# Six of eight column blocks of the gate maps as seven half products, and the norm's multiplication on GpSimd

### What does this kernel compute?

```
u = rmsnorm(h, norm_mix_g)                      # D_MODEL 1024
z = u @ w_in                                    # q, k, v, pz, and the gates ga, gp (1024 columns each)
a = dilated_attention(q, k, v)                  # 256 wide
p = pooled(pz)                                  # 768 wide
merged = sigmoid(ga) * (a @ w_att_out) + sigmoid(gp) * (p @ w_pool_out)
h = h + merged @ w_out
m = rmsnorm(h, norm_mlp_g)
h = h + square(relu(m @ w_mlp_in)) @ w_mlp_out
y = rmsnorm(h, norm_final_g)
```

### What does the change do?

For column blocks 2 to 7 the gate maps run in six steps (three pairs of column blocks, two halves of the tokens). In each, both gates are computed from quarters of `uT` and of the weights by seven products of half depth, with ScalarE and VectorE carrying partial sums between PSUM banks, and the attention and pool maps stand between the products. Sums of the gates' weights (`gate_sums`) and of the tokens (`u_sum`) are made by VectorE ahead. The preparation of the MLP's weights goes in 16 pieces over four buffers, in place of 8 over two; `wo` and some rows of `h` are loaded at other points; GpSimd makes `hb`.

```diff
-NPREP = 8
-PREP_AT = (7, 8, 12, 13, 17, 18, 22, 23)
+NPREP = 16
...
+def gate_banks(n):
+    return {"a": ((0, 1), (2, 3))[n % 2], "e": ((2, 3), (0, 1))[n % 2], "d": (4, 5), "b": (6, 7)}
+
+
+GATE_PARTS = {"11": (0, 0), "12": (1, 0), "21": (0, 1), "22": (1, 1)}
+GATE_ORDER = (("p1", "M11", "W11", "a", True), ("x", "S3", "T3", "d", True), ("v", "S2", "T2", "b", False),
+              ("p2", "M12", "W21", "a", False), ("u", "S1", "T1", "b", False), "11", ("y", "M22", "T4", "d", False),
+              "22", ("w", "S4", "W22", "b", False), "21", "12")
+MAP_BANKS = {"11": "e", "22": "a", "21": "e", "12": "a"}
+GATE_STEPS = 6
+
+PREP_AT = {("it", 2): (0, 1), ("it", 3): (2, 3), ("it", 7): (4, 5), (1, "v"): (6, 7), (2, "v"): (8, 9), (2, "11"): (10,),
+           (3, "v"): (11,), (3, "11"): (12,), (3, "21"): (13,), (4, "v"): (14,), (4, "11"): (15,)}
+
+GSUM_AT = {("it", 2): ((1, 0), (1, 1)), ("it", 6): ((2, 0),), (1, "11"): ((2, 1),), (2, "12"): ((3, 0),), (3, "11"): ((3, 1),)}
+USUM_AT = {("it", 4): ((0, "S1"), (0, "S2")), ("it", 5): ((0, "S4"),), ("it", 6): ((0, "S3"),), (0, "v"): ((1, "S1"), (1, "S2")),
+           (0, "11"): ((1, "S4"),), (0, "21"): ((1, "S3"),)}
+PREP_BUF = (0, 1, 2, 3, 0, 1, 2, 3, 0, 1, 2, 0, 1, 2, 0, 1)
...
+    for n in range(GATE_STEPS):
+        bank = gate_banks(n)
+        for item in GATE_ORDER:
+            for x in range(2):
+                if isinstance(item, str):
+                    B.fill(("gm", n, item, x), bank[MAP_BANKS[item]][x], "dve")
+                    continue
+                name = item[0]
+                if name == "v":
+                    B.put(("gput_b", n, x), bank["b"][x])
+                B.fill(("gq", n, name, x), bank[item[3]][x], "dve" if name == "u" else "act", name not in ("p1", "v"))
+                if name == "v":
+                    B.put(("gput_d", n, x), bank["d"][x])
...
+        prep = [V(o, 7 * KB, BF16, "p (s n) -> p s n", s=7) for o in (112, 119, 168, 160)]
...
+        GS = [V(80 + 2 * i, 2 * KB) for i in range(8)]
+        G_SLOT = {"11": 0, "21": 2, "12": 4, "22": 6}
+
+        def quarters(m, t0, sums):
+
+            out = {"M%d%d" % (T + 1, k + 1): m[:, 4 * k:4 * k + 4, t0 + 512 * T:t0 + 512 * T + 512] for T in range(2) for k in range(2)}
+            out["S3"] = out["M21"]
+            out["S1"], out["S2"], out["S4"] = sums
+            return out
+
+        UP = [quarters(uT, 1024 * Tp, [V(180 + 12 * Tp + 4 * i, 4 * KB, BF16, "p (k t) -> p k t", k=4) for i in range(3)])
+              for Tp in range(2)]
+        WG = {}
+        for jp in range(1, 4):
+            for x, gate in enumerate(("ga", "gp")):
+                w = w_at["%s%d" % (gate, jp)]
+                homes = ((178, 179, 204), (205, 206, 142)) if jp == 2 else ((140, 141, 54), (55, 176, 177))
+                parts = {"W%d%d" % (k + 1, n + 1): w[:, 4 * k:4 * k + 4, 128 * n:128 * n + 128] for k in range(2) for n in range(2)}
+                parts["T3"] = parts["W12"]
+                for o, name in zip(homes[x], ("T1", "T2", "T4")):
+                    parts[name] = V(o, KB, BF16, "p (k n) -> p k n", k=4)
+                WG[jp, x] = parts
...
-            for j in range(8):
+            for j in range(2):
...
+            for n in range(GATE_STEPS):
+                jp, Tp = 1 + n // 2, n % 2
+                for item in GATE_ORDER:
+                    if isinstance(item, str):
+                        c, t = GATE_PARTS[item]
+                        j, T = 2 * jp + c, 2 * Tp + t
+                        es_, ts = slice(j * 128, (j + 1) * 128), slice(T * 512, (T + 1) * 512)
+                        dense(pe, ("gm", n, item, 0), [(wat[:, kc, es_], aT[:, kc, ts]) for kc in range(2)])
+                        dense(pe, ("gm", n, item, 1), [(Wc[:, m, es_], pooled[:, m, ts]) for m in range(6)])
+                        continue
+                    name, mp, wp, _, opens = item
+                    if name == "p1" and Tp == 0:
+                        loaded(pe, "ga%d" % jp)
+                        loaded(pe, "gp%d" % jp)
+                    if name == "x":
+                        if jp == 1:
+                            pe.wait_ge(usum_done, 4 * (Tp + 1))
+                        if Tp == 0:
+                            pe.wait_ge(gsum_done, 8 * jp)
+                    for x in range(2):
+                        key = ("gq", n, name, x)
+                        if name == "p2":
+                            emptied(pe, [("gput_b", n, x)])
+                        if name == "u":
+                            emptied(pe, [("gput_d", n, x)])
+                        o = claim(pe, key)[:, 0:512]
+                        for kc in range(4):
+                            inst = pe.matmul(o, lhsT=WG[jp, x][wp][:, kc, :], rhs=UP[Tp][mp][:, kc, :],
+                                             start=opens and kc == 0, stop=kc == 3, skip_group_check=True)
+                        inst.then_inc(ps_full[at[key][0]], 1)
...
-                if s % 4 == 0:
-                    pe.wait_ge(merged_done, 4 * 7 + s // 4 + 1)
+                if s % 8 == 0:
+                    pe.wait_ge(merged_done, 28 + s // 2)
...
-            for it in range(32):
+            for it in range(8):
...
+            def gate_buffer_left(n, i):
+
+                act.wait_ge(merged_done, 8 + 4 * (n - 1) + i if n else 8)
+
+            def sigmoids(n, name, part):
+                for x in range(2):
+                    key = ("gq", n, name, x)
+                    act.activation(out=GS[G_SLOT[part] + x], in_=w512(full(act, key)), func=AF.Sigmoid).then_inc(ps_done[at[key][0]], 1)
+
+            for n in range(GATE_STEPS):
+                for x in range(2):
+                    key = ("gput_b", n, x)
+                    full(act, ("gq", n, "p1", x))
+                    ps = claim(act, key)
+                    act.activation(out=ps[:, 0:512], in_=w512(psf[at["gq", n, "p1", x][0]]), func=AF.Copy).then_inc(ps_done[at[key][0]], 1)
+                gate_buffer_left(n, 2)
+                for x in range(2):
+                    key = ("gq", n, "x", x)
+                    act.activation(out=GS[6 + x], in_=w512(full(act, key)), func=AF.Copy).then_inc(ps_done[at[key][0]], 1)
+                sigmoids(n, "p2", "11")
+                for x in range(2):
+                    emptied(act, [("gq", n, "u", x)])
+                    act.activation(out=GS[6 + x], in_=GS[6 + x], func=AF.Sigmoid).then_inc(sig22_done, 1)
+                gate_buffer_left(n, 3)
+                sigmoids(n, "y", "21")
+                gate_buffer_left(n, 4)
+                sigmoids(n, "w", "12")
...
+            def u_sum(Tp, name):
+
+                n = 4 * Tp + ("S1", "S2", "S4", "S3").index(name)
+                out, in0, in1, op = {"S1": ("S1", "M21", "M22", ALU.add), "S2": ("S2", "S1", "M11", ALU.subtract),
+                                     "S4": ("S4", "M12", "S2", ALU.subtract), "S3": ("S3", "M11", "M21", ALU.subtract)}[name]
+                if name in ("S2", "S4"):
+                    dve.wait_ge(usum_done, n)
+                dve.tensor_tensor(out=UP[Tp][out], in0=UP[Tp][in0], in1=UP[Tp][in1], op=op).then_inc(usum_done, 1)
+
+            def gate_sums(jp, x):
+
+                n = 8 * (jp - 1) + 4 * x
+                W11, W12, W21, W22, T1, T2, T4 = (WG[jp, x][name] for name in ("W11", "W12", "W21", "W22", "T1", "T2", "T4"))
+                loaded(dve, "%s%d" % (("ga", "gp")[x], jp))
+                dve.tensor_tensor(out=T1, in0=W12, in1=W11, op=ALU.subtract).then_inc(gsum_done, 1)
+                dve.wait_ge(gsum_done, n + 1)
+                dve.tensor_tensor(out=T2, in0=W22, in1=T1, op=ALU.subtract).then_inc(gsum_done, 1)
+                dve.tensor_tensor(out=W12, in0=W22, in1=W12, op=ALU.subtract).then_inc(gsum_done, 1)
+                dve.wait_ge(gsum_done, n + 2)
+                dve.tensor_tensor(out=T4, in0=W21, in1=T2, op=ALU.subtract).then_inc(gsum_done, 1)
+
+            def sums_at(place):
+                for n in PREP_AT.get(place, ()):
+                    prep_sums(n)
+                for jp, x in GSUM_AT.get(place, ()):
+                    gate_sums(jp, x)
+                for Tp, name in USUM_AT.get(place, ()):
+                    u_sum(Tp, name)
...
+            def gated(n, part):
+
+                c, t = GATE_PARTS[part]
+                j, T = 2 * (1 + n // 2) + c, 2 * (n % 2) + t
+                gate = {"11": "p2", "21": "y", "12": "w"}
+                buf = [GS[G_SLOT[part] + x] for x in range(2)]
+                for x in range(2):
+                    key = ("gm", n, part, x)
+                    if part == "22":
+                        dve.wait_ge(sig22_done, 2 * n + x + 1)
+                    else:
+                        emptied(dve, [("gq", n, gate[part], x)])
+                    dve.tensor_tensor(out=buf[x], in0=w512(full(dve, key)), in1=buf[x], op=ALU.mult).then_inc(ps_done[at[key][0]], 1)
+                emptied(dve, [("gm", n, part, x) for x in range(2)])
```

(120 more changed lines are left out.)

37 lines of the change are left out of this document (11 added, 26 removed).

### What did one profiled run look like?

One profiled execution on the slowest core, in us unless ns is written; L12 is line 12 of the kernel. 1 busy time (PEld: TensorE's weight loads), 2 busy tenths in 40 slices (PEclk: granted clock), 3 DMA queues, 4 the chain that ended last, 5 costly groups with the idle time before them and its releaser, 6 DMA issues.

```text
span 935.8 us, 16674 instructions; the slowest of 8 cores (934.7 to 935.8 us)
## 1 busy us (share of the span) xinstructions
PE 898.7 (96%) x5162; PEld 480.8 (51%) x5162; DVE 645.7 (69%) x901; ACT 430.2 (46%) x779; POOL 77.3 (8%) x115
## 2 busy tenths in 40 slices
PE   2899999999999999999999999999999999999996
PEld 1457868476877544444444444444444444444443
DVE  4797145588688646564557869695959796888857
ACT  4686257645577522222223362525343484434253
POOL 2121020100200111101000000000000000000000
PEclk9999999999999999999999999999999999999999
DMA  8984322220604598899849577575756666595914
GB/s 239 324 249 68 46 49 44 49 38 2 68 17 64 80 180 177 174 156 158 236 134 277 95 113 158 91 158 91 156 92 140 109 121 127 102 227 87 238 47 158
DMA packets 47941, 120.20 MB, mean 128 GB/s; under 512 B 22896, under 2 KB 22896, under 8 KB 41712
## 3 DMA queue, kind: packets, MB, share of 16 engines
q0 software_dynamic: 19328, 69.83, 45.0%
q1 hardware_dynamic: 28528, 49.29, 16.8%
HBM read 151.20 MB, written 16.78 MB: 179 GB/s over the span
## 4 chain that ended last, share of the span: by engine, by line
PE 89%; ACT 3%; issue 3%; DVE 2%; DMA 2%; DVEq 0%; SPq 0%; ACTq 0%; POOLq 0%
PE psf L533 23%; PE psf L788 20%; PE psf L841 18%; PE psf L577 8%; PE psf L581 6%; PE psf L588 3%; PE psf L798 3%; PE psf L611 1%; PE psf L659 1%; DMA arena<-w_in 1%; DMA arena<-xh 1%; PE psf L725 1%; ACT arena L912 1%; PE psf L653 1%; PE psf L673 1%
## 5 line engine op out<-in xcount | busy, mean ns | idle before, releaser
L533 PE MATMUL psf<-arena 128*128 128x512 bf16 x1024 | 221.7, 379 | 0.0
L788 PE MATMUL psf<-arena 128*128 128x512 bf16 x896 | 194.8, 379 | 0.7 <-ACT psf L1029 0.7
L841 PE MATMUL psf<-arena 128*128 128x512 bf16 x784 | 170.4, 379 | 0.0
L533 PEld LDWEIGHTS psf<-arena 128*128 128x128 bf16 x1024 | 100.0, 98 | 119.9
L788 PEld LDWEIGHTS psf<-arena 128*128 128x128 bf16 x896 | 87.5, 98 | 106.8 <-issue 1.6
L1304 DVE SCALAR_TENSOR_TENSOR arena<-psf,arena 128x512 f32<-128x512 f32 x184 | 128.5, 746 | 9.7 <-PE psf L798 5.8
L841 PEld LDWEIGHTS psf<-arena 128*128 128x128 bf16 x784 | 76.7, 98 | 92.5
L577 PE MATMUL psf<-arena 128*128 128x512 bf16 (+1 forms) x480 | 113.8, 378 | 4.3 <-DMA arena<-w_in 3.7
L1029 ACT ACTIVATE psf<-psf 128x512 f32<-128x512 f32 x60 | 33.3, 592 | 138.2 <-PE psf L788 93.8
L1270 DVE TENSOR_TENSOR arena<-psf,arena 128x512 f32<-128x512 f32 x64 | 44.0, 691 | 73.1 <-PE psf L533 73.1
L1018 ACT ACTIVATE arena<-psf 128x512 f32<-128x512 f32 x64 | 38.1, 597 | 118.4 <-PE psf L533 118.4
(11 more groups left out here) (109 smaller groups left out, 916.4 us busy)
## 6 DMA issues: line engine op xcount, KB each, us to landing
arena<-xh SPq DMA_DIRECT2D x48, 512.0 KB, 10.3
arena<-w_m POOLq DMA_DIRECT2D x24, 1024.0 KB, 10.3
arena<-w1t POOLq DMA_DIRECT2D x8, 2048.0 KB, 18.6
arena<-w_in POOLq DMA_DIRECT2D x20, 512.0 KB, 10.1
arena<-w_m POOLq DMA_DIRECT2D x16, 512.0 KB, 12.6
w1t<-arena SPq DMA_DIRECT2D x8, 1024.0 KB, 6.6
y<-arena SPq DMA_DIRECT2D x15, 512.0 KB, 3.3
arena<-w_m POOLq DMA_DIRECT2D x16, 256.0 KB, 15.0
```

Of the source, the lines that this page charges most:

```text
L533: inst = pe.matmul(o, lhsT=l, rhs=r, start=i == 0, stop=i == len(pairs) - 1)
L788: inst = pe.matmul(o, lhsT=w1_part(wp, kc, 2 * g + x), rhs=MP[ps][mp][:, kc, :], start=opens and kc == 0, stop=kc == 3, skip_group_check=True)
L841: inst = pe.matmul(o, lhsT=HP[hp][:, f, q * 128:(q + 1) * 128], rhs=WP[wp][:, f, :], start=opens and f == 0, stop=f == 3, skip_group_check ...
```

### How fast was the old version?

| what | us |
|---|---|
| median of 3 runs (lowest, highest) | 937.63 (937.13, 937.76) |
| the profiled execution, its own time | 937.42 |
| its span on the slowest core (all cores) | 935.8 (934.7 to 935.8) |
| TensorE busy in the span | 898.7 (96%) |
| VectorE, ScalarE, GpSimd busy | 645.7, 430.2, 77.3 |

### Faster or slower?

The kernel now needs 0.72% more time.

| what | before | after |
|---|---|---|
| median of 20 runs, us | 937.6 | 944.9 |
| ratio after / before | | 1.0072, interval [1.0058, 1.0087] |
| the profiled execution, its time / its span, us | 937.42 / 935.8 | 941.03 / 938.4 |
| spans of the 8 cores in it, us | 934.7 to 935.8 | 929.2 to 938.4 |
| TensorE, VectorE, GpSimd busy, us | 898.7, 645.7, 77.3 | 888.0, 666.0, 133.2 |

The kernel became 0.7% slower where 0.95% faster was forecast.

What follows compares the result with a forecast made beforehand. TensorE was taken to set the end, its gate matmuls following each other without a wait. 937.6 - 10.4 (matmuls removed) + 1.5 (wait for the output projection's weights) = 928.7 us, range 926.3 to 934.0.

Steps and rivals of the forecast that it cites:

- the condition under which it counts: Matmuls taken out of the gates shorten the run as long as the other engines and the transfers keep up.
- The saving itself: Gates: 12 block products, each 28 matmuls in place of 32; 48 x 0.2165 = 10.4 us, all on the path.
- VectorE's sums: Gate steps: operations 11.1 us plus weight sums 6.7 us make 17.8 us, which fits a step of 19.05 us.
- 5 us of slack: Gate steps: products are interleaved with the attention and pool maps, so a late sum has some 5 us.
- The output projection's weights: Load issued about 20 us into step 4, 18 us before need; landing in 14 to 22 us, wait about 1.5 us.
- the way to the other side: Prepared weights late, 2 MB load at crowded rate, landing some 15 us after need: 942 us; slower was given 0.09.
- GpSimd's multiplication: Per token tile it takes about 3.0 us, by half of its dearest row (5.96 us), within 3.46 us available.
- only the turns wait for it: Of GpSimd's multiplication: nothing but the turns waits for its result; no time was added for it.
- one likely wait: About 1.5 us for the output projection's weights in the likely case, added to the time.

### Why was the prediction wrong?

Two stretches serve below: the gate stretch, from the first pooling product to the first addition of the output projection (176.5 us before), and the MLP's first chunk, from the first product of its first map to the first of its second (25.0 us before). A step is one pair of column blocks on half of the tokens. Core 6 is the slowest core of the changed kernel's profile.

**The main cause.** The change put three waits into TensorE's program, two of them on transfers, and the forecast saving of 10.4 us was spent on them and on stretches at half clock behind the first two. With all three causes taken out (VectorE's weight sums moved, 1 MB of the output projection's weights and 1.5 MB of the MLP's prepared sums not loaded) cores 4 to 7 spanned 925.0 us in the median, against 935.3 us for the kernel before on the same cores: 10.3 us less. The mechanism of the saving was right; the condition under which it counts was not met. No run shows a kernel that loads everything and has none of these waits: the fastest one that loads everything, with the sums moved alone, took 939.2 us, where the kernel before took 938.1 on that chip.

**The saving itself: right.** Forecast were 48 matmuls fewer, 10.4 us. Once nothing waited, the gate stretch on cores 4 to 7 was 9.2 to 10.2 us shorter than before, and TensorE on cores 5 and 7, where all matmuls are on record, was busy 9.8 and 10.6 us less. That the spans fell by 10.3 us, so near to 10.4, is in part luck: the first chunk was 0.8 to 0.9 us shorter too, on which the prediction put nothing and which no run explains.

**VectorE's sums: the step failed.** The prediction added up VectorE's work within a step and gave a late sum 5 us of slack; what VectorE does in the iterations ahead of the steps it put at nothing. There 16 weight sums of 0.42 us, 6.1 us in a row, stand before evictions that TensorE needs 4 us after they begin. TensorE waited 3.2 to 3.7 us there on every core. With the sums moved, and nothing else, the gate stretch fell by 5.2 us in the median and the time from 944.5 to 939.2 us. Within the steps the sums did fit, but for one: on five cores VectorE waited 2.2 to 4.5 us for a load of the MLP's weights in step 4, and TensorE up to 1.7 us for VectorE.

**The output projection's weights: the wait was right, its size not.** Forecast was an issue some 20 us into step 4, 18 us before the weights are needed, 14 to 22 us to landing, and a wait of about 1.5 us. On the slowest core they were issued 20.5 us before TensorE was ready and took 23.1 us; over the cores they took 18.8 to 23.1 us, and the waits were 0 to 3.4 us. The issue came latest, at 459 to 462 us in place of 456 to 458, on the cores on which the MLP's weights came late: the way to the other side that the prediction had named, in small. A wait of some 3 us cost more than itself. On core 6 the waits of the gate stretch sum to 6.4 us, while the stretch is 10.7 us longer than the median with all three causes taken out (177.2 against 166.5). The other 4.3 us fit the stretches at a granted clock of 0.50 behind the two waits; no run separates them. With half of the weights left out the gate stretch fell by 3.9 us in the median, where 1.5 had been forecast.

**GpSimd's multiplication: the price was near, "only the turns wait for it" was wrong.** About 3.0 us per tile was forecast, from half of another operation's time, and 2.6 us measured in the mean: 2.35 us alone, some 3.1 us beside VectorE's token sums. That it came so near is in part luck. The step that failed is the wait: the program of VectorE has four token sums between its last additions, and they wait for the turns, the transposes of the multiplied tiles. Before, the first map's weights (1 MB) were loaded ahead of the output projection and the prepared sums (2 MB) at its start, at 482.8 us. The change issues both in its midst, and two more rows of h with them. On the slowest core the transpose of tile 7 then took 14.6 us, VectorE waited 5.1 us for it, and TensorE 2.8 us at the start of the MLP. That it was the transfer and not GpSimd, two runs show. With three quarters of the 2 MB load left out, both waits were gone on all cores while GpSimd multiplied as before. With all three causes taken out, one core's token sums ran at half their pace beside GpSimd (9.9 us for the four in place of 4.9), and TensorE did not wait. Giving the multiplication back to VectorE was no remedy: 947.5 us.

**Slowest of eight.** The prediction took one likely wait for the kernel. Waits on transfers differ by core and by run: in the changed kernel the median core spanned 936.2 us, the fastest of a run 930.7, the slowest 941.8 us. Before, with no such waits, all cores agreed within 1.1 us in the profile and within 1.2 to 2.6 us in nine more runs. The time is the worst of eight draws, so a wait that is small in the middle is charged at its largest. That fits what half of the projection's weights left out bought, 3.9 us of the gate stretch and no time clear of the scatter: the two slowest cores were then ones that waited 6.1 and 6.8 us at the start of the MLP. Why they waited longer there than in the changed kernel stays open.

### What carries over to other kernels?

When work is taken from the engine that sets the end, look at each consumer ahead of and behind the changed stage for what now stands before it in the same engine's program, not only at busy time per step. A load moved from an idle stretch to shortly before its use turns into a wait that varies by core, and the slowest core sets the time; moving it again can cost more if the new place has transfers of its own (953.9 us with the load of the prepared sums moved up to tile 0, where it met the rows of h). Allow more than its own length for a wait of TensorE: behind some waits of 2.4 to 3.8 us the clock was at half and cost another 1.7 us, behind others as long it was not.

### What did the runs show of the hardware?

- The token sums of VectorE (two bf16 operands in SBUF, 2048 columns) took 1.22 us alone and 2.18 us when they began during a multiplication on GpSimd (3.39 us where one began 0.04 us after it); GpSimd's 128x1024 multiplication took 2.35 us alone and 3.1 us when a token sum had begun 0.3 us before it, which then kept its 1.22 us. VectorE's additions with one operand in PSUM stayed at 0.69 us. The Trainium skill ("GPSIMD Engine Reference", Specifications) states that GpSimd shares its SBUF interfaces with VectorE and contends with VectorE instructions that have two SBUF inputs; the trace agrees, 1.22 against 2.18 us.
- A DMA transpose of 256 KB landed in 3.0 us at best and in 14.6 us when a 2 MB load had been issued 0.14 us ahead of it on another queue. In the kernel before, the longest took 6.4 to 8.7 us over the cores.
- The granted clock was 0.50 behind the 2.84 us wait in the gates and 1.00 behind a wait of the same length at the start of the MLP, on one core of one execution. With the prepared sums loaded at tile 0, waits of 3.3 and 3.7 us for the projection's weights were followed by 256 matmuls in 55.4 us, which is the full rate.
